# Order of the weight chunks, and the long convolution in three parts, in a gated hybrid block on eight cores

## The chip, the cores and the metric

The kernel runs on one Trainium2 chip, as one program on its 8 cores. The metric is the device time in microseconds (us) of the slowest core. The tokens are divided: each core computes 128 of the 1,024 rows of the output and reads all weights itself.

## The reference

One layer with three parallel branches, all in fp32, for 1,024 tokens of width 1,024 and a memory of 256 rows (cut to what is computed):

```
u = rmsnorm(x);  proj = u @ w_in          # 12 groups of 1,024 columns
ya = silu(z_a) * b_a * dwconv3(c_a * xin_a)            @ w_out_a
yb = val * sigmoid(gate)                                # 31 taps, causal
yb = silu(layernorm(dwconv31(yb) + bias)) * silu(z_b)   @ w_out_b
yx = silu(z_x) * softmax(q k^T) v                       @ w_out_x     # k, v = rmsnorm(mem) @ w_kv
out = rmsnorm(x + (sig(g_a)*ya + sig(g_b)*yb + sig(g_x)*yx) @ w_o)
```

## The kernel before

**Weights.** They come in 72 chunks of 1 MB (128 partitions x 2,048 fp32), in the order of `CHUNK_ORDER`; a chunk's place in it is its number here. SP loads them into 10 slots of `raw` (`load`, L423) and waits before chunk c until PE has done c-9 chunks (`chunk_done` counts them). x comes first, then chunks 0 to 2, the parameters (with the convolution's taps), chunks 3 to 7, `mem_cols` (the memory by channels), chunks 8 to 19, `mem_rows`, and the rest.

**Three kinds of chunk.** A *pair chunk* (gate, val, c_a, x_a; `whole_pair`, L1091) goes to PE as it was loaded, in fp32. It gives two blocks of 128 channels, channels on partitions, for the core's 128 tokens and those before them that the convolution needs. A *row chunk* (`part`) and a *key chunk* (`key_part`) are taken in two roundings of fp32: ACT writes the high part `w_hi` (L490, 4 slots), DVE the rest `w_lo = raw - w_hi` (L750, over raw). PE then does high by high and low by high (L1058, L1059, for keys L1103, L1104), and, once `w_lo` is there, high by low (L1064, L1110). `past(c, ahead)`, in the programs of ACT and of DVE, rounds up to chunk c + ahead, does the convolution's steps that the table `CHUNK_STEPS` gives chunk c (the first number for ACT, the second for DVE), and then waits until PE has done c. The orders of these calls are written out by hand for each engine.

**The long convolution.** 31 taps on each of 8 blocks of 128 channels of `glu`, into `conv_b`. ACT does 24 taps: tap 0 writes `conv_b` with the bias (L471, "begins" the block), each other one is a product into a slot of `tap_products` (L477). DVE adds a tap's products for four blocks at once (`add_products`, L723, 128x512), and does the other 7 taps itself as fused multiply-adds (`taps`, L738, 128x128). The blocks go in two halves of four; a half begins when its two glu pairs are done (`glu_done`), and there are four product slots. Steps begin after chunk 3 (`CONV_FROM`). All is done after chunk v part 0,1; then `ln_sum` (L921) starts the LayerNorm, and behind it stand the scaling of the scores (`prob`, L925), their peak and `exp` on ACT (L645).

**The memory.** `mem_round` on ACT (L530) and `mem_rest` on DVE (L803) split `mem_cols` into two roundings; k and v need them.

## Time and profile before

| | |
|---|---|
| Runs, median (lowest to highest of 3) | 282.56 us (282.13 to 282.61) |
| The profiled execution's own time | 282.33 us |
| Its span, slowest core (core 7) | 280.6 us; the eight cores 278.0 to 280.6 |
| Mean granted clock of PE, core 7 | 0.988 |
| Busy: PE, PE's weight loads, DVE, ACT | 265.4, 232.5, 224.6, 213.1 us |
| PE busy from 100 to 163 us | 63.00 of 63.00 us |
| Read from HBM | 79.45 MB, 285 GB/s over the span |

Times within the profile are in us from the start of the span. PE is the matrix engine, ACT the scalar engine, DVE the vector engine, SP the one that issues the loads. An entry in brackets in a row in order of time is the idle time of that engine just before it, and what ended it. A matmul's end is modelled, so chunks are measured from start to start. The clock is a share of full speed.

### The profile page before, as it was taken

What the parts mean: (1) busy time and instruction counts of PE and PEld (TensorE: products, weight loads), DVE (VectorE), ACT (ScalarE), POOL (GpSimd) and SP (SyncE); (2) the same over time, 40 slices, a digit from 0 to 9 for tenths busy, and PEclk for the clock granted to TensorE, in tenths of its full rate; (3) what the DMA queues carried; (4) which work ended last, traced back from release to release, by engine and by line L of the source; (5) the groups of instructions that cost most, each with busy time, mean ns of one, the idle gap of its engine ahead of it and who ended that gap; (6) DMA issues with size and microseconds to landing.
All of it is one profiled execution on the core that took longest, in us unless ns stands there. A gap on an engine that the chain in (4) does not pass through costs nothing.

```text
span 280.6 us, 4160 instructions; the slowest of 8 cores (278.0 to 280.6 us)
## 1 busy us (share of the span) xinstructions
PE 265.4 (95%) x1554; PEld 232.5 (83%) x1554; DVE 224.6 (80%) x263; ACT 213.1 (76%) x349; POOL 0.7 (0%) x6
## 2 busy tenths in 40 slices
PE   7899998985999899999999999999999999999992
PEld 7799996865999799999999888888887888888892
DVE  0632417888994999999889999888959999999973
ACT  2333548969999999799998995459899887767363
POOL 0000000000000000000000000000000000000000
PEclk9999999997999999999999999999999999999997
DMA  6999999999999999999999996446989999999001
GB/s 159 312 309 334 335 332 341 336 335 347 343 325 339 335 338 328 339 317 352 326 333 335 343 320 250 154 150 207 300 264 294 297 311 343 320 348 303 13 0 75
DMA packets 11540, 80.24 MB, mean 286 GB/s; under 512 B 1280, under 2 KB 1408, under 8 KB 2048
## 3 DMA queue, kind: packets, MB, share of 16 engines
q1 hardware_dynamic: 11520, 79.98, 86.4%
q8 instruction: 12, 0.20, 0.4%
q14 instruction: 8, 0.07, 0.1%
HBM read 79.45 MB, written 0.52 MB: 285 GB/s over the span
## 4 chain that ended last, share of the span: by engine, by line
PE 50%; ACT 19%; DMA 11%; DVE 10%; issue 5%; SPq 3%; DVEq 0%; ACTq 0%
PE main L1064 12%; DMA raw<-weights 11%; PE main L1058 11%; PE main L1059 11%; PE main L1091 10%; ACT w_hi L490 7%; ACT tap_products L477 6%; DVE w_lo L750 5%; SPq L423 2%; PE turn L1116 1%; ACT conv_b L663 1%; DVE conv_b L723 1%; PE main L1132 1%; PE main L1126 1%; PE main L1127 1%
## 5 line engine op out<-in xcount | busy, mean ns | idle before, releaser
L750 DVE TENSOR_TENSOR w_lo<-raw,w_hi 128x2048 fp32r<-128x2048 f32 x56 | 126.9, 2283 | 23.2 <-ACT w_hi L490 23.2
L490 ACT ACTIVATE w_hi<-raw 128x2048 fp32r<-128x2048 f32 x56 | 106.0, 1907 | 15.1 <-DMA raw<-weights 8.5
L477 ACT ACTIVATE tap_products<-glu,param 128x128 f32<-128x128 f32 x184 | 57.5, 389 | 4.0 <-DVE conv_b L723 4.0
L1091 PEld LDWEIGHTS main<-u,raw 128*128 128x128 f32 x448 | 56.0, 190 | 1.0
L1091 PE MATMUL main<-u,raw 128*128 128x130 f32 (+1 forms) x448 | 56.5, 284 | 0.0
L1058 PE MATMUL main<-w_hi,u_hi 128*128 128x512 f32 x128 | 52.2, 408 | 1.4 <-ACT w_hi L490 1.4
L1059 PE MATMUL main<-w_hi,u_lo 128*128 128x512 f32 x128 | 50.5, 394 | 0.0
L1064 PE MATMUL main<-w_lo,u_hi 128*128 128x512 f32 x128 | 35.6, 399 | 1.7 <-DVE w_lo L750 1.7
L723 DVE TENSOR_TENSOR conv_b<-conv_b,tap_products 128x512 f32<-128x512 f32 x46 | 31.6, 686 | 3.7 <-DVE conv_b L723 2.6
L1064 PEld LDWEIGHTS main<-w_lo,u_hi 128*128 128x128 f32 x128 | 23.6, 188 | 9.1 <-DVE w_lo L750 3.7
L1058 PEld LDWEIGHTS main<-w_hi,u_hi 128*128 128x128 f32 x128 | 24.0, 188 | 6.7 <-ACT w_hi L490 1.3
L1059 PEld LDWEIGHTS main<-w_hi,u_lo 128*128 128x128 f32 x128 | 24.1, 188 | 4.8
L1103 PE MATMUL main<-mem_hi,w_hi 128*128 128x256 f32 x64 | 16.5, 296 | 3.8 <-ACT w_hi L490 3.8
L738 DVE SCALAR_TENSOR_TENSOR conv_b<-glu,param,conv_b 128x128 f32<-128x128 f32 x56 | 16.3, 346 | 1.5
L1103 PEld LDWEIGHTS main<-mem_hi,w_hi 128*128 128x128 f32 x64 | 13.0, 203 | 4.3 <-issue 4.2
L1104 PE MATMUL main<-mem_lo,w_hi 128*128 128x256 f32 x64 | 16.3, 293 | 0.0
L1104 PEld LDWEIGHTS main<-mem_lo,w_hi 128*128 128x128 f32 x64 | 13.1, 204 | 0.1
L1058 PE MATMUL main<-w_hi,mem_hi 128*128 128x512 f32 x32 | 12.8, 401 | 0.0
L1059 PE MATMUL main<-w_hi,mem_lo 128*128 128x512 f32 x32 | 12.6, 395 | 0.0
L1091 PE MATMUL main<-xt_gained,raw 128*128 128x158 f32 x64 | 8.9, 299 | 0.3 <-DMA raw<-weights 0.3
L1091 PEld LDWEIGHTS main<-xt_gained,raw 128*128 128x128 f32 x64 | 8.6, 190 | 0.5 <-DMA raw<-weights 0.5
L1064 PE MATMUL main<-w_lo,mem_hi 128*128 128x512 f32 x32 | 8.8, 395 | 0.0
(174 smaller groups left out, 316.6 us busy)
## 6 DMA issues: line engine op xcount, KB each, us to landing
raw<-weights SPq DMA_DIRECT2D x72, 1024.0 KB, 11.6
mem_cols<-mem_t SPq DMA_DIRECT2D x1, 1024.0 KB, 30.9
mem_rows<-mem SPq DMA_DIRECT2D x1, 1024.0 KB, 27.1
...
```

Source lines behind the costliest of these rows:

```text
L423: sp.dma_start(raw[:, c % RAW_SLOTS, :], weights[c]).then_inc(raw_loaded[c % RAW_SLOTS], 16)
L477: act.activation(tap_products[:, g % PRODUCT_SLOTS, b, :], window, ACT.Copy, scale=weight).then_inc(tap_multiplied, 1)
L490: act.activation(w_hi[:, m % HI_SLOTS, :], raw[:, n % RAW_SLOTS, :], ACT.Copy).then_inc(hi_done, 1)
L723: dve.tensor_tensor(conv_b[:, rows, :], conv_b[:, rows, :], tap_products[:, g % PRODUCT_SLOTS, :, :], ALU.add).then_inc(tap_added, 1)
L738: dve.scalar_tensor_tensor(out=conv_b[:, c, :], in0=glu[:, c, ACT_TAPS + tap:ACT_TAPS + tap + TOK], scalar=param[:, at:at + 1], in1=conv_b ...
L750: dve.tensor_tensor(w_lo[:, n % RAW_SLOTS, :], raw[:, n % RAW_SLOTS, :], w_hi[:, m % HI_SLOTS, :].bitcast(F32), ALU.subtract).then_inc(lo_ ...
L1058: pe.matmul(into, rows_hi[:, at, rows], hi, start=at == 0, stop=False)
L1059: pe.matmul(into, rows_lo[:, at, rows], hi, start=False, stop=False)
L1064: last = pe.matmul(into, rows_hi[:, at, rows], lo, start=False, stop=at == KB - 1)
L1091: last = pe.matmul(into[:, b, :], raw[:, c % RAW_SLOTS, cols], rows[:, at, first:WIN], start=at == 0 and b == 0, stop=at == KB - 1 and b = ...
L1103: pe.matmul(into, hi, mem_hi[:, at, :], start=at == 0 and b % 2 == 0, stop=False)
L1104: pe.matmul(into, hi, mem_lo[:, at, :], start=False, stop=False)
```

## The change

`CHUNK_ORDER` begins with the eight gate and val chunks in turns, then g_a, k and z_b in another order. The convolution goes in three parts of blocks, (0,1), (2,3) and (4 to 7); a part begins with its own glu pairs, so part 0 after the first. ACT does 22 taps, DVE 9. `tap_products` holds 16 blocks, that is 8 taps' products of a part of two blocks or 4 of the last part, in the same memory. Within a part, the product of a tap waits until its slot was added; the first products of parts 1 and 2 wait until all adds of the part before are done. The step tables are new (`FIRST_STEPS` for single chunks). Chunk 0 is loaded in two halves with a semaphore each. The hand-written orders of ACT, DVE and PE follow the new chunk order; the diff leaves out the repeating waits of `multiply_taps`, `add_products` and `taps`.

```diff
-CHUNK_ORDER = ([("gate", 0, 0), ("val", 0, 0), ("gate", 0, 1), ("val", 0, 1), ("g_a", 0, 0),
-                ("gate", 1, 0), ("g_a", 0, 1), ("val", 1, 0), ("g_a", 1, 0),
-                ("gate", 1, 1), ("g_a", 1, 1), ("val", 1, 1), ("z_b", 0, 0)]
-               + [("k", 0, 0), ("z_b", 0, 1), ("k", 0, 1), ("z_b", 1, 0),
-                  ("k", 1, 0), ("z_b", 1, 1), ("k", 1, 1), ("z_a", 0, 0)]
-               + [("c_a", 0, 0), ("z_a", 0, 1), ("x_a", 0, 0), ("z_a", 1, 0),
+CHUNK_ORDER = (in_turns("gate", "val")
+               + [("g_a", 0, 0), ("g_a", 0, 1), ("k", 0, 0), ("g_a", 1, 0), ("k", 0, 1), ("g_a", 1, 1),
+                  ("z_b", 0, 0), ("k", 1, 0), ("z_b", 0, 1), ("z_b", 1, 0), ("k", 1, 1), ("z_b", 1, 1)]
+               + [("z_a", 0, 0), ("c_a", 0, 0), ("z_a", 0, 1), ("x_a", 0, 0), ("z_a", 1, 0),
                   ("c_a", 0, 1), ("z_a", 1, 1), ("x_a", 0, 1), ("b_a", 0, 0),
                   ("c_a", 1, 0), ("b_a", 0, 1), ("x_a", 1, 0), ("b_a", 1, 0),
                   ("c_a", 1, 1), ("b_a", 1, 1), ("x_a", 1, 1)]
...
-ACT_TAPS = 24
-CONV_HALVES = 2
-HALF_KB = KB // CONV_HALVES
-ACT_PRODUCTS = ACT_TAPS * HALF_KB
-OWN_TAPS = (TAPS_B - ACT_TAPS) * HALF_KB
+ACT_TAPS = 22
+PARTS = ((0, 2), (2, 4), (4, 8))
 ADDS = ACT_TAPS - 1
-PRODUCT_SLOTS = 4
-
-CONV_FROM = CHUNK_AT["val", 0, 1]
-CHUNK_STEPS = {"gate": (11, 4), "val": (11, 4), "g_a": (3, 0), "z_b": (3, 0), "k": (8, 3), "c_a": (7, 3), "x_a": (7, 3),
-               "z_a": (2, 0), "b_a": (2, 0), "q": (3, 0), "v": (4, 2)}
+ACT_PRODUCTS = [(part, tap, b) for part, (first, end) in enumerate(PARTS) for tap in range(ACT_TAPS)
+                for b in range(first, end)]
+FUSED_TAPS = [(part, tap, b) for part, (first, end) in enumerate(PARTS) for tap in range(ACT_TAPS, TAPS_B)
+              for b in range(first, end)]
+PRODUCT_BLOCKS = 16
...
+CONV_FROM = CHUNK_AT["val", 0, 0]
+CHUNK_STEPS = {"c_a": (5, 4), "x_a": (5, 4), "z_a": (2, 0), "b_a": (2, 0), "z_b": (2, 0), "k": (6, 3), "q": (4, 0),
+               "v": (10, 5)}
+FIRST_STEPS = {("gate", 0, 1): (10, 3), ("val", 0, 1): (10, 3), ("gate", 1, 0): (10, 4), ("val", 1, 0): (8, 4),
+               ("gate", 1, 1): (8, 4), ("val", 1, 1): (2, 0), ("g_a", 1, 0): (2, 0), ("g_a", 1, 1): (2, 0)}
...
 def conv_steps(c):
-    return CHUNK_STEPS.get(CHUNK_ORDER[c][0], (0, 0)) if c > CONV_FROM else (0, 0)
+    chunk = CHUNK_ORDER[c]
+    return FIRST_STEPS.get(chunk, CHUNK_STEPS.get(chunk[0], (0, 0))) if c > CONV_FROM else (0, 0)
...
+def product_slot(part, tap):
+
+    width = PARTS[part][1] - PARTS[part][0]
+    g = part * ADDS + tap - 1
+    return g % (PRODUCT_BLOCKS // width) * width
...
-        tap_products = sbuf("tap_products", [P, PRODUCT_SLOTS, HALF_KB, TOK], at=at)
+        tap_products = sbuf("tap_products", [P, PRODUCT_BLOCKS, TOK], at=at)
...
+            sp.dma_start(raw[:, 0, 0:CHUNK // 2], weights[0, :, 0:CHUNK // 2]).then_inc(first_half_loaded, 16)
+            sp.dma_start(raw[:, 0, CHUNK // 2:CHUNK], weights[0, :, CHUNK // 2:CHUNK]).then_inc(raw_loaded[0], 16)
...
+                        g = part * ADDS + tap - 1
+                        slots = PRODUCT_BLOCKS // (end - first)
+                        if c == first and tap > slots:
+                            act.wait_ge(tap_added, g - slots + 1)
+                        elif c == first and part:
+                            act.wait_ge(tap_added, part * ADDS)
...
-            gate_pair(0, 1)
-            past(pair_at("val", 0), 1)
-            gate_pair(1, 1)
-            past(pair_at("val", 1), 1)
-            row_past("g_a", 0, 0, 2)
-            gate_pair(2, 2)
+            gate_pair(0, 0)
+            past(pair_at("val", 0), 0)
+            gate_pair(1, 0)
+            past(pair_at("val", 1), 0)
+            gate_pair(2, 0)
+            past(pair_at("val", 2), 0)
+            mem_round(range(KB // 2))
+            gate_pair(3, 0)
+            mem_round(range(KB // 2, KB))
+            past(pair_at("val", 3), 1)
+            row_past("g_a", 0, 0, 1)
             row_past("g_a", 0, 1, 2)
             gate_a_rows(0)
-            past(pair_at("val", 2), 2)
-            row_past("g_a", 1, 0, 2)
-            mem_round(range(KB // 2))
-            gate_pair(3, 2)
-            row_past("g_a", 1, 1, 2)
...
-            past(pair_at("gate", 1), 1)
             dve.wait_ge(param_loaded, 16)
-            glu_pair(1, 1)
-            row_past("g_a", 0, 0, 2)
-            past(pair_at("gate", 2), 1)
+            past(pair_at("gate", 1), 0)
+            glu_pair(1, 0)
+            past(pair_at("gate", 2), 0)
+            glu_pair(2, 0)
+            mem_rest(range(KB // 2))
+            past(pair_at("gate", 3), 0)
+            mem_rest(range(KB // 2, KB))
+            glu_pair(3, 1)
+            row_past("g_a", 0, 0, 1)
             row_past("g_a", 0, 1, 2)
-            glu_pair(2, 1)
+            row_past("k", 0, 0, 2)
...
+            row_past("g_a", 1, 1, 2)
+            row_past("z_b", 0, 0, 2)
+            row_past("k", 1, 0, 2)
...
-            add_products(CONV_HALVES * ACT_PRODUCTS)
-            taps(CONV_HALVES * OWN_TAPS)
...
-                wait_loaded(pe, c)
+                if c:
+                    wait_loaded(pe, c)
+                else:
+                    pe.wait_ge(first_half_loaded, 16)
...
+                        if at == KB // 2:
+                            wait_loaded(pe, c)
...
+            pe.wait_ge(gate_done, 1)
+            whole_pair("gate", 2)
+            pe.wait_ge(glu_done, 1)
+            whole_pair("val", 2)
+            pe.wait_ge(gate_done, 2)
+            whole_pair("gate", 3)
+            pe.wait_ge(glu_done, 2)
+            whole_pair("val", 3)
             pe.wait_ge(u_lo_done, 1)
             part("g_a", 0, 0)
-            pe.wait_ge(gate_done, 1)
-            whole_pair("gate", 2)
             part("g_a", 0, 1)
-            pe.wait_ge(glu_done, 1)
...
             pe.wait_ge(gate_done, 3)
             pe.wait_ge(glu_done, 3)
             pe.wait_ge(mem_lo_done, KB)
             key_part(0, 0)
-            part("z_b", 0, 1)
+            part("g_a", 1, 0)
```

ACT, around the first rounding of the memory. Before, from the second gate pair on (`w_hi` is a rounded chunk, `tap_products` a tap's product, `mem_hi` the memory's high part, `gate` and `merged` sigmoids):

```order
L523 ACTIVATE gate<-main 128x316
L490 ACTIVATE w_hi<-raw 128x2048
L477 ACTIVATE tap_products<-glu,param 128x128 x3
L540 ACTIVATE merged<-main 128x512
L477 ACTIVATE tap_products<-glu,param 128x128 x11
L490 ACTIVATE w_hi<-raw 128x2048
L477 ACTIVATE tap_products<-glu,param 128x128 x3
L530 ACTIVATE mem_hi<-mem_cols,mem_gains 128x256 x4
L477 ACTIVATE tap_products<-glu,param 128x128 x11
```

and with the change, from the third gate pair on (a line number is 15 or 16 higher there for the same statement):

```order
L538 ACTIVATE gate<-main 128x316
L492 ACTIVATE tap_products<-glu,param 128x128 x8
L545 ACTIVATE mem_hi<-mem_cols,mem_gains 128x256 x4
L492 ACTIVATE tap_products<-glu,param 128x128 x6
L483 ACTIVATE conv_b<-glu,param 128x128 x2
L538 ACTIVATE gate<-main 128x316
L545 ACTIVATE mem_hi<-mem_cols,mem_gains 128x256 x4
L505 ACTIVATE w_hi<-raw 128x2048
L492 ACTIVATE tap_products<-glu,param 128x128 x2
L505 ACTIVATE w_hi<-raw 128x2048 x3
L555 ACTIVATE merged<-main 128x512
```

Roundings of weights stood between all of this; now the first stands behind the second half of `mem_hi`, and two products stand between it and the next three.

DVE, from the last rounding of the memory to the third w_lo, with the change:

```order
L819 SCALAR_TENSOR_TENSOR mem_lo<-mem_cols,mem_gains,mem_hi 128x256 x4
L766 TENSOR_TENSOR w_lo<-raw,w_hi 128x2048
L739 TENSOR_TENSOR conv_b<-conv_b,tap_products 128x256 x3
L812 TENSOR_TENSOR glu<-main,gate 128x316
L766 TENSOR_TENSOR w_lo<-raw,w_hi 128x2048
L739 TENSOR_TENSOR conv_b<-conv_b,tap_products 128x256
L766 TENSOR_TENSOR w_lo<-raw,w_hi 128x2048 x3
L754 SCALAR_TENSOR_TENSOR conv_b<-glu,param,conv_b 128x128 x3
```

The last three adds of part 0 and the last glu now stand between the first w_lo and the second.

DVE, around the end of the convolution, before:

```order
L750 TENSOR_TENSOR w_lo<-raw,w_hi 128x2048
L723 TENSOR_TENSOR conv_b<-conv_b,tap_products 128x512
L738 SCALAR_TENSOR_TENSOR conv_b<-glu,param,conv_b 128x128 x2
L766 TENSOR_TENSOR v_lo<-main,v_hi 128x2x512
L723 TENSOR_TENSOR conv_b<-conv_b,tap_products 128x512
L921 TENSOR_REDUCE ln_sum<-conv_b 128x128
L750 TENSOR_TENSOR w_lo<-raw,w_hi 128x2048
```

and with the change:

```order
L766 TENSOR_TENSOR w_lo<-raw,w_hi 128x2048
L739 TENSOR_TENSOR conv_b<-conv_b,tap_products 128x512 x2
L754 SCALAR_TENSOR_TENSOR conv_b<-glu,param,conv_b 128x128 x5
L782 TENSOR_TENSOR v_lo<-main,v_hi 128x2x512
L739 TENSOR_TENSOR conv_b<-conv_b,tap_products 128x512 x3
L937 TENSOR_REDUCE ln_sum<-conv_b 128x128
L766 TENSOR_TENSOR w_lo<-raw,w_hi 128x2048
```

Ahead of v_lo stands one add more and there are five taps for two; between v_lo and ln_sum stand three adds for one.

## Rows read from the trace of the kernel before

**Rows 1.** The page, busy time and share of the span of each engine.
```profile
PE 265.4 (95%) x1554; PEld 232.5 (83%) x1554; DVE 224.6 (80%) x263; ACT 213.1 (76%) x349; POOL 0.7 (0%) x6
```

**Rows 2.** Table of waits, PE's: total us, times, longest us.
```profile
PE main L1103 <- ACT w_hi L490: 3.8, 1, 3.8
...
PE main L1064 <- DVE w_lo L750: 1.7, 4, 0.9
...
PE main L1058 <- ACT w_hi L490: 1.4, 2, 1.1
```

**Rows 3.** PE in order of time: start, us; idle before it in brackets.
```profile
10.64 8.87 PE L1091 MATMUL main<-xt_gained,raw 128*128 128x158 f32 x64 [0.26 <-DMA raw<-weights]
...
27.84 0.50 PE L1058 MATMUL main<-w_hi,u_hi 128*128 128x512 f32 x1
...
30.75 4.46 PE L1091 MATMUL main<-u,raw 128*128 128x158 f32 x32
...
34.94 0.50 PE L1058 MATMUL main<-w_hi,u_hi 128*128 128x512 f32 x1
...
66.18 0.55 PE L1103 MATMUL main<-mem_hi,w_hi 128*128 128x256 f32 x1 [3.81 <-ACT w_hi L490]
...
76.03 0.28 PE L1103 MATMUL main<-mem_hi,w_hi 128*128 128x256 f32 x1
...
81.63 0.39 PE L1058 MATMUL main<-w_hi,u_hi 128*128 128x512 f32 x1
...
84.42 0.28 PE L1103 MATMUL main<-mem_hi,w_hi 128*128 128x256 f32 x1
...
99.57 0.43 PE L1058 MATMUL main<-w_hi,u_hi 128*128 128x512 f32 x1
```

**Rows 4.** Stretches: busy time by engine, granted clock, DMA share, GB/s.
```profile
66.00:70.00 4.00, 3.82 (x21) 3.85 (x22) 3.79 (x6) 4.00 (x10) 0.00 (x0) 0.60 1.02 360
70.00:100.00 30.00, 29.11 (x212) 27.11 (x211) 25.20 (x27) 29.37 (x53) 0.00 (x0) 1.00 1.00 335
```

**Rows 5.** ACT in order of time, chunk 8's w_hi and four memory blocks.
```profile
41.44 1.91 ACT L490 ACTIVATE w_hi<-raw 128x2048 fp32r<-128x2048 f32 x1 [3.73 <-DMA raw<-weights]
...
62.55 1.69 ACT L530 ACTIVATE mem_hi<-mem_cols,mem_gains 128x256 fp32r<-128x256 f32 x4
```

**Rows 6.** mem_cols: issue to landing in us, and its issue on SP.
```profile
mem_cols<-mem_t SPq DMA_DIRECT2D x1, 1024.0 KB, 30.9
...
7.70 1.49 SPq L431 DMA_DIRECT2D mem_cols<-mem_t  x1
```

**Rows 7.** Costliest groups: count | busy us, mean ns | idle before, releaser.
```profile
L750 DVE TENSOR_TENSOR w_lo<-raw,w_hi 128x2048 fp32r<-128x2048 f32 x56 | 126.9, 2283 | 23.2 <-ACT w_hi L490 23.2
...
L477 ACT ACTIVATE tap_products<-glu,param 128x128 f32<-128x128 f32 x184 | 57.5, 389 | 4.0 <-DVE conv_b L723 4.0
...
L723 DVE TENSOR_TENSOR conv_b<-conv_b,tap_products 128x512 f32<-128x512 f32 x46 | 31.6, 686 | 3.7 <-DVE conv_b L723 2.6 <-ACT tap_products L477 0.8
...
L738 DVE SCALAR_TENSOR_TENSOR conv_b<-glu,param,conv_b 128x128 f32<-128x128 f32 x56 | 16.3, 346 | 1.5
```

**Rows 8.** DVE in order of time, around ln_sum.
```profile
176.55 1.23 DVE L766 TENSOR_TENSOR v_lo<-main,v_hi 128x1024 fp32r<-128x1024 f32 x1 [1.55 <-ACT v_hi L640]
...
178.41 2.00 DVE L921 TENSOR_REDUCE ln_sum<-conv_b 128x128 f32<-128x1024 f32 x1
```

**Rows 9.** ACT in order of time, the second q_hi and the last exp.
```profile
169.87 0.60 ACT L623 ACTIVATE q_hi<-turn 128x512 fp32r<-128x512 f32 x1 [1.36 <-PE main L1064]
...
188.07 0.50 ACT L645 ACTIVATE prob<-prob,stat 128x256 f32<-128x256 f32 x1
```

**Rows 10.** PE in order of time, from the LayerNorm's mean on.
```profile
183.65 0.38 PE L1244 MATMUL turn<-ln_sum,ones 128*128 128x128 f32 x2
...
189.47 1.03 PE L1251 MATMUL turn<-ident,prob 128*128 128x128 f32 x8
...
216.24 1.20 PE L1064 MATMUL main<-w_lo,u_hi 128*128 128x512 f32 x4 [0.31 <-DVE w_lo L750]
```

More of the change, by code:

```diff
@@ L306, in build @@
         chunk_done = sem("chunk_done")
+        first_half_loaded = sem("first_half_loaded")
         xt_loaded = sem("xt_loaded")
@@ L459, in multiply_taps @@
             def multiply_taps(count):
-                for i in range(multiplied[0], min(multiplied[0] + count, CONV_HALVES * ACT_PRODUCTS)):
-                    f, (tap, b) = i // ACT_PRODUCTS, divmod(i % ACT_PRODUCTS, HALF_KB)
-                    c = f * HALF_KB + b
+                for i in range(multiplied[0], min(multiplied[0] + count, len(ACT_PRODUCTS))):
+                    part, tap, c = ACT_PRODUCTS[i]
+                    first, end = PARTS[part]
                     weight = param[:, PC_CONV_B + tap * KB + c:PC_CONV_B + tap * KB + c + 1]
@@ L467, in multiply_taps @@
                         act.wait_ge(param_loaded, 16)
-                    if tap == 0 and b == 0:
-                        act.wait_ge(glu_done, (f + 1) * PAIRS // CONV_HALVES)
+                    if tap == 0 and c == first:
+                        act.wait_ge(glu_done, end // PAIR)
                     if tap == 0:
@@ L473, in multiply_taps @@
                     else:
-                        g = f * ADDS + tap - 1
-                        if g >= PRODUCT_SLOTS and b == 0:
-                            act.wait_ge(tap_added, g - PRODUCT_SLOTS + 1)
-                        act.activation(tap_products[:, g % PRODUCT_SLOTS, b, :], window, ACT.Copy,
+                        g = part * ADDS + tap - 1
[4 more added lines that the diff above has]
+                            act.wait_ge(tap_added, part * ADDS)
+                        act.activation(tap_products[:, product_slot(part, tap) + c - first, :], window, ACT.Copy,
                                        scale=weight).then_inc(tap_multiplied, 1)
@@ L709, in add_products @@
             def add_products(products):
-                while added[0] < CONV_HALVES * ADDS:
+                while added[0] < len(PARTS) * ADDS:
                     g = added[0]
-                    f, tap = g // ADDS, g % ADDS + 1
-                    if f * ACT_PRODUCTS + (tap + 1) * HALF_KB > products:
+                    part, tap = g // ADDS, g % ADDS + 1
+                    first, end = PARTS[part]
+                    if first * ACT_TAPS + (tap + 1) * (end - first) > products:
                         break
-                    rows = slice(f * HALF_KB, (f + 1) * HALF_KB)
-                    dve.wait_ge(conv_begun, (f + 1) * HALF_KB)
-                    dve.wait_ge(tap_multiplied, (g + 1) * HALF_KB)
+                    at = product_slot(part, tap)
+                    dve.wait_ge(conv_begun, end)
+                    dve.wait_ge(tap_multiplied, first * ADDS + tap * (end - first))
                     if g:
@@ L1170, in _ @@
             key_part(0, 0)
-            part("z_b", 0, 1)
+            part("g_a", 1, 0)
             key_part(0, 1)
-            pe.wait_ge(g_a_done, 2)
-            part("z_b", 1, 0)
+            part("g_a", 1, 1)
+            pe.wait_ge(g_a_done, 1)
+            part("z_b", 0, 0)
             pe.wait_ge(gate_done, PAIRS)
```

76 lines of the change are left out of this document (32 added, 44 removed).

## The prediction

> **What bounds the kernel now.** I read the page's busy times first, then the table of waits, then TensorE (PE) in order of time, then ScalarE (ACT) and VectorE (DVE) where PE waits. PE is busy 265.4 of 280.6 us [rows 1], so a change pays only where it fills a gap of PE, and costs only where it opens one. PE waited 3.8 us for one rounded chunk w_hi, 1.4 us in two times for others, and 1.7 us in four times for a w_lo [rows 2]. All of it but 0.31 lies between 42 and 93 us: 6.6 us. There is lost clock too: after the 3.81 us wait the first matmul of 256 columns took 0.55 us [rows 3], and from 66 to 70 us the mean granted clock was 0.60 [rows 4]. That is PE at the lower of its two levels (1.2 of 2.4 GHz) for 0.8 of these 4 us, a loss of 1.6. The 0.31 comes late; a long chain on ACT and DVE stands behind it, to which I come below.
>
> What a chunk costs PE is in the starts of the same stretch: the first four pair chunks 27.84 - 10.64 = 17.2 us; a later one 34.94 - 30.75 = 4.19; a key chunk 81.63 - 76.03 = 5.60; a row chunk 84.42 - 81.63 = 2.79 [rows 3], two thirds of it (1.87) before it needs w_lo.
>
> **First part: all gate and val chunks first.** The pairs need no rounding, so PE has eight chunks in a row that wait for the weight stream alone. With half of chunk 0 landing sooner PE needn't wait its 0.26 us and starts at 10.38. The pairs end at 10.4 + 17.2 + 4 x 4.19 = 44.3. PE takes 4.2 us a pair chunk and the stream brings one in 3.13 (1.05 MB at 335 GB/s [rows 4]), so it doesn't starve; chunk 8 was rounded as it landed, at 41.44 [rows 5].
>
> But ACT's new order puts that w_hi behind the rounding of the memory. mem_cols lands at 7.70 + 30.9 = 38.6 [rows 6]. Half of its blocks take 1.6 us (four in 1.69 with their overlap [rows 5]), to 40.2, when gate pair 3 is done on PE as well (44.3 - 4.2). Then come eight tap steps at 57.5/184 = 0.31 us [rows 7], 2.5 in all, a sigmoid at 0.4 (an estimate, as one block of the memory), the other four blocks, 1.6, and w_hi, 1.9 [rows 5]: 46.6. **PE waits 2.3 us.** DVE's w_lo takes 2.28 [rows 7], to 48.9, where PE's high half ends at 48.5: 0.4 more, and the first part of g_a ends at 49.9.
>
> What is queued next matters more. ACT's next step is the first product of part 1, which by the new rule waits until all adds of part 0 are done. Three of these stand on DVE behind that w_lo. No row shows an add of 128x256. It lies between half of the 128x512 one (0.343) and all of it (0.686 [rows 7]); 128x512 takes 0.686 and a subtraction of 128x1024 1.23 [rows 8], 1.06 ns a column, which makes 0.42. I take that, nearer the lower end, since two sizes of like operations give it. An add that follows another at once also waits some 0.2 for it (2.6 us in all [rows 7]): 0.62 each. So the third ends at 50.6, two products at 51.2, and w_hi of the second part of g_a, queued behind them, at 53.1: **PE waits 3.2 us**, then 0.4 for its w_lo (55.4), and this chunk ends at 56.3. Four key and six row chunks follow without a wait, as ACT and DVE have fewer tap steps between the roundings than before (38 for 100): 22.4 + 16.8 = 39.2 us, so z_a begins at 95.5 where it was 99.57 [rows 3]. That is 4.1 us gained, if the clock holds. PE's waits of 2.3, 0.4, 3.2 and 0.4 stand within 12 us; 3.2 is nearer to the 3.8 after which the clock fell than to the 1.1 [rows 2] after which it didn't. I take one fall, which costs 1.6 less the 0.4 that PE would wait anyway. Gain: **2.9 us**. Bounds: 7.2 with half the waits and no fall, nothing with each long wait a us longer and the fall in full.
>
> The page "VectorE: DVE Perf Modes" of the Trainium skill (section on the TRN2 errata) says that an operation on SBUF pays a fixed latency whatever its size, so that many small tiles pay it often; that speaks against parts of two blocks. The rows bear it out: 0.686 less 512 x 1.06 ns leaves 0.14 us. Were cost by columns alone, an add would be 0.343 and the 3.2 us wait 0.2 shorter.
>
> **Second part: who does which tap.** ACT has 176 steps (168 products, 8 that begin a block) where it had 192 (184 and 8): 16 x 0.31 = 5.0 us less. DVE gets 16 fused taps more at 16.3/56 = 0.29 [rows 7], 4.7 us, and 42 narrow and 21 wide adds for 46 wide ones: 42 x 0.62 + 21 x 0.89 = 44.7 against 46 x 0.89 = 40.9, 3.8 more. Most of this hides. Ahead of 44 us DVE now has no weights to round. From z_a to the last q chunk PE didn't wait once, and DVE's adds and taps cost about the same there by both tables (21 x 0.89 + 24 x 0.29 = 25.7; 2 x 0.62 + 17 x 0.89 + 32 x 0.29 = 25.6). The cover is PE's own work, and it ends at v.
>
> **Third part: the v chunks, where it is not hidden.** The tables give a v chunk 10 steps and 5 taps, where it had 4 and 2. Up to ln_sum, from which the LayerNorm starts, DVE has six taps more (1.7 us), one add more ahead of v_lo (0.9) and two more behind it (1.8): 4.4. Ahead of v_lo it had idled 1.55 [rows 8]; that leaves 2.9. ACT has four steps more in the q chunks and six more in the first v chunk (3.1 us) before its second q_hi, for which it had waited 1.36 [rows 9]; so that comes 1.7 late and DVE, 0.9 late itself, may wait up to 0.8 more for it. I take 0.6. So ln_sum starts **3.5 us later, measured against PE**. Behind it on DVE stand a w_lo, the scaling of the scores and their peak, and behind these exp on ACT. PE took the mean at 183.65 [rows 10], 3.2 after ln_sum's end (178.41 + 2.00 [rows 8]), so it waits 0.3 there. It took exp's output at 189.47 [rows 10], 0.9 after that was ready (188.07 + 0.50 [rows 9]), so 2.3 more. The rest comes out at 216.24, where PE waited already and no slack is left. Cost: 3.5 us. Bounds: 1.8, if only the two adds behind v_lo count, and 5.2, if the idle time absorbs nothing.
>
> **Sum.** -2.9 + 3.5 = +0.6 us against this execution's 282.33: 282.9. It ran 0.2 below the median of the three runs, 282.56, so 283.2. From 217 us on nothing changes: all engines arrive there in the same relation as before.
>
> **Edits that I cost at nothing.** One DMA issue more on SP: SP mostly waits for free slots, ten chunks ahead; if it fell behind, chunk 0's second half, wanted at 12.6, would be late first. SP's waits themselves: slots are freed in the order in which they are filled. PSUM: each pair waits for what freed its bank a chunk or more ago. mem_rows: still behind chunk 19. In all of these the cover is PE's 4.2 us a pair chunk against the stream's 3.13.
>
> **Rivals.**
> *The v chunks absorb their work* (0.20), the faster side. The place is DVE between the last q chunk and ln_sum. For it: ACT and DVE have more of the convolution behind them when z_a begins. Against it: DVE follows PE chunk by chunk, so that a lead isn't kept. It decides from a lead of 3.5 us at the first v chunk. Time: 282.6 - 2.9 = 279.7.
> *The early waits don't come* (0.10): ACT reaches chunk 8 by 42.4, and the adds of part 0 are done before it. Against it stands the landing of mem_cols. Without the four waits, 6.3 us, and without the fall z_a begins at 89.2: 282.6 - 10.4 + 3.5 = 275.7 in full; with half of it, 278.9.
> *The clock holds* (0.17). For it: no single wait is as long as 3.8. Time: 282.6 - 4.1 + 3.5 = 282.0. The page "TensorE: Matmul & The Clock Gate" of the Trainium skill (Part 1) says that the throttled clock is the default and that activity releases it; by that rule the wait ahead of the transposes of prob, too, could bring a fall, and with both the time would be up to 284.8.
> *ACT is starved by the weight stream from c_a on* (0.12), slower yet. 18 chunks and mem_rows after 41.44, chunk 26 lands at 41.4 + 19 x 3.13 = 100.9. ACT rounds five chunks ahead and, with PE 3 to 4 us earlier, asks for it at 98 to 99. I have it catch up by the q chunks, as it has two steps fewer for each pair and row. If it stays 2 us behind, all of it reaches q_hi, v_lo and ln_sum: 285.2. That the change doesn't do what it says, its early taps waiting for one another and ending no sooner, would come out in the same place and at no less.
>
> **How the numbers follow.** My forecast has 0.41; its own range is -2.9 + 1.8 to -2.9 + 5.2, or 281.5 to 284.9. The range given adds the first rival and leaves out most of the second and the last: 279.0 to 285.0. A measurement of this kernel can tell some 0.2% (0.56 us) from no change. Faster: 0.20 + 0.10 + half of 0.17 = 0.38. Same: the other half and 0.10 of my own case, whose lower part lies there, 0.18. Slower: 0.32 and 0.12, 0.44.
>
> **What would show it.** Right: PE's waits for w_hi near 44 (2.3 us) and near 50 (3.2), with a clock under 1.0 between 46 and 57; z_a at 95 to 97; ACT's first product of part 1 waiting for an add; three adds between v_lo and ln_sum and hardly any idle time ahead of v_lo; PE waiting 2 to 3 us for exp. Wrong: z_a before 93, w_hi of chunk 8 done before 44, ACT still late by the stream at the first q chunk, or PE without a wait between 175 and 215 us.

## The result, and the profile after

The changed kernel took 284.38 us (median; 283.95 to 284.76, 4 runs) against 282.59 us (282.13 to 282.89, 4 runs) for the kernel before, run beside it: a ratio of 1.0061, 95% interval 1.0041 to 1.0080. It is slower, by some 1.8 us, more than the 0.2% that a measurement tells from nothing. The forecast was 283.2 us. The profiled execution took 283.95 us at a span of 282.2 on core 0; core 7, the slowest before, had 280.6.

The page and the table of waits of the changed kernel, the rows that answer to [rows 1] and [rows 2]:

```profile
PE 266.1 (94%) x1554; PEld 233.3 (83%) x1554; DVE 230.1 (82%) x296; ACT 209.2 (74%) x333; POOL 0.7 (0%) x6
```
```profile
PE main L1074 <- ACT w_hi L505: 5.7, 2, 2.9
...
ACT tap_products L492 <- DVE conv_b L739: 4.1, 2, 3.9
```

PE's busy time is what it was, 0.7 us more. The waits between 42 and 93 us, one of 3.8 and five of at most 1.1, became two long ones for w_hi. PE in order of time, core 0, at the two g_a chunks, at the first key chunk, at z_a, and from the LayerNorm's mean on (compare [rows 3, 10]):

```profile
47.12 0.47 PE L1074 MATMUL main<-w_hi,u_hi 128*128 128x512 f32 x1 [2.78 <-ACT w_hi L505]
...
49.36 1.20 PE L1080 MATMUL main<-w_lo,u_hi 128*128 128x512 f32 x4
53.47 0.79 PE L1074 MATMUL main<-w_hi,u_hi 128*128 128x512 f32 x1 [2.92 <-ACT w_hi L505]
...
58.75 0.41 PE L1124 MATMUL main<-mem_hi,w_hi 128*128 128x256 f32 x1
...
98.12 0.40 PE L1074 MATMUL main<-w_hi,u_hi 128*128 128x512 f32 x1
...
182.16 0.38 PE L1265 MATMUL turn<-ln_sum,ones 128*128 128x128 f32 x2
190.16 1.09 PE L1272 MATMUL turn<-ident,prob 128*128 128x128 f32 x8 [2.01 <-ACT prob L660]
...
214.29 1.20 PE L1080 MATMUL main<-w_lo,y_a_hi 128*128 128x512 f32 x4 [0.39 <-DVE w_lo L766]
```

z_a begins at 98.12 for 99.57 on core 7 before: 1.45 us ahead. The mean comes at 182.16 for 183.65, still 1.49 ahead. Then PE waits 2.01 and 0.39 us, and the lead is gone and more: the transposes of prob are at 190.16 where they were at 189.47. The first matmul of the second g_a chunk took 0.79 us where others take 0.47. Stretches of the same core, PE's busy time, granted clock, DMA share and GB/s:

```profile
48.00:54.00 6.00, 2.95 (x11) 0.86 0.96 345
54.00:60.00 6.00, 6.00 (x21) 0.57 1.01 340
60.00:70.00 10.00, 10.00 (x76) 1.00 0.99 330
```

PE was at the lower level (1.2 of 2.4 GHz) for most of 54 to 60 us, and that chunk took 58.75 - 53.47 = 5.28 us where a row chunk that waits for nothing takes 2.79. What ACT did meanwhile, in order of time:

```profile
43.49 1.69 ACT L545 ACTIVATE mem_hi<-mem_cols,mem_gains 128x256 fp32r<-128x256 f32 x4
45.08 1.89 ACT L505 ACTIVATE w_hi<-raw 128x2048 fp32r<-128x2048 f32 x1
50.92 0.69 ACT L492 ACTIVATE tap_products<-glu,param 128x128 f32<-128x128 f32 x2 [3.95 <-DVE conv_b L739]
51.52 5.50 ACT L505 ACTIVATE w_hi<-raw 128x2048 fp32r<-128x2048 f32 x3
```

ACT stood 3.95 us idle at the first product of part 1, which waits for the last add of part 0, and w_hi of chunk 9 stood behind it. DVE at the v chunks, to be held against [rows 8]:

```profile
170.40 0.68 DVE L782 TENSOR_TENSOR q_lo<-turn,q_hi 128x512 fp32r<-128x512 f32 x1
...
174.91 1.40 DVE L754 SCALAR_TENSOR_TENSOR conv_b<-glu,param,conv_b 128x128 f32<-128x128 f32 x5
176.23 1.22 DVE L782 TENSOR_TENSOR v_lo<-main,v_hi 128x1024 fp32r<-128x1024 f32 x1
177.37 0.68 DVE L739 TENSOR_TENSOR conv_b<-conv_b,tap_products 128x512 f32<-128x512 f32 x1
178.24 0.69 DVE L739 TENSOR_TENSOR conv_b<-conv_b,tap_products 128x512 f32<-128x512 f32 x1 [0.20 <-DVE conv_b L739]
179.14 0.69 DVE L739 TENSOR_TENSOR conv_b<-conv_b,tap_products 128x512 f32<-128x512 f32 x1 [0.20 <-DVE conv_b L739]
179.86 1.99 DVE L937 TENSOR_REDUCE ln_sum<-conv_b 128x128 f32<-128x1024 f32 x1
```

The idle time of 1.55 us ahead of v_lo is gone, three adds stand behind it for one, and ln_sum starts 2.30 us before PE's mean (182.16 - 179.86) where it started 5.24 before it (183.65 - 178.41): 2.9 us later against PE. v_lo waits for v_hi, which ACT writes; ACT there, first on core 7 of the kernel before, then on core 0 of the changed one:

```profile
175.42 1.03 ACT L640 ACTIVATE v_hi<-main 128x1024 fp32r<-128x1024 f32 x1 [1.99 <-PE main L1064]
```
```profile
171.85 1.86 ACT L492 ACTIVATE tap_products<-glu,param 128x128 f32<-128x128 f32 x6
173.92 1.28 ACT L492 ACTIVATE tap_products<-glu,param 128x128 f32<-128x128 f32 x4 [0.20 <-DVE conv_b L739]
175.11 1.01 ACT L655 ACTIVATE v_hi<-main 128x1024 fp32r<-128x1024 f32 x1
```

v_hi began 8.23 us before the mean (183.65 - 175.42) and begins 7.05 before it now (182.16 - 175.11); v_lo began 7.10 before it and begins 5.93 before it now. So both engines come into v_lo 1.2 us late, ACT ending v_hi at 176.12, DVE ready at 176.23 without an idle moment.

### The profile page after: what moved, and what is told of

The parts are those of the page before. It is cut to its first block, busy times and chain, and to the rows that moved or that the text cites. A ratio compares the mean times of both kernels' runs of the same rounds, so it can differ in the third digit from the quotient of the medians.

```text
span 282.2 us, 4234 instructions; the slowest of 8 cores (279.7 to 282.2 us)
## 1 busy us (share of the span) xinstructions
PE 266.1 (94%) x1554; PEld 233.3 (83%) x1554; DVE 230.1 (82%) x296; ACT 209.2 (74%) x333; POOL 0.7 (0%) x6
## 4 chain that ended last, share of the span: by engine, by line
PE 59%; DVE 19%; ACT 10%; issue 8%; DMA 2%; DVEq 1%; ACTq 0%
PE main L1112 16%; PE main L1080 11%; PE main L1074 11%; PE main L1075 10%; DVE w_lo L766 10%; DVE conv_b L739 3%; ACT w_hi L505 3%; PE main L1125 3%; PE main L1124 3%; PE main L1131 3%; DMA x_and_gains<-x_t 2%; DVE conv_b L754 1%; ACT tap_products L492 1%; ACT mem_hi L545 1%; ACT conv_b L678 1%
## 5 line engine op out<-in xcount | busy, mean ns | idle before, releaser
L492 ACT ACTIVATE tap_products<-glu,param 128x128 f32<-128x128 f32 x168 | 52.7, 390 | 5.1 <-DVE conv_b L739 4.1
L1112 PE MATMUL main<-u,raw 128*128 128x130 f32 (+1 forms) x448 | 55.8, 284 | 0.0
L1075 PE MATMUL main<-w_hi,u_lo 128*128 128x512 f32 x128 | 51.4, 401 | 0.0
L739 DVE TENSOR_TENSOR conv_b<-conv_b,tap_products 128x256 f32<-128x256 f32 (+1 forms) x63 | 32.2, 511 | 7.7 <-DVE conv_b L739 3.6
L1080 PEld LDWEIGHTS main<-w_lo,u_hi 128*128 128x128 f32 x128 | 24.4, 192 | 7.3 <-DVE w_lo L766 1.3
L754 DVE SCALAR_TENSOR_TENSOR conv_b<-glu,param,conv_b 128x128 f32<-128x128 f32 x72 | 20.6, 347 | 2.8 <-ACT conv_b L483 1.1
L1124 PE MATMUL main<-mem_hi,w_hi 128*128 128x256 f32 x64 | 15.3, 281 | 0.0
L1125 PE MATMUL main<-mem_lo,w_hi 128*128 128x256 f32 x64 | 15.2, 281 | 0.0
L1124 PEld LDWEIGHTS main<-mem_hi,w_hi 128*128 128x128 f32 x64 | 12.2, 191 | 0.2
L1125 PEld LDWEIGHTS main<-mem_lo,w_hi 128*128 128x128 f32 x64 | 12.2, 191 | 0.2
```

The costliest lines, as they stand in the source:

```text
L492: act.activation(tap_products[:, product_slot(part, tap) + c - first, :], window, ACT.Copy, scale=weight).then_inc(tap_multiplied, 1)
L739: dve.tensor_tensor(conv_b[:, first:end, :], conv_b[:, first:end, :], tap_products[:, at:at + end - first, :], ALU.add).then_inc(tap_added, 1)
L754: dve.scalar_tensor_tensor(out=conv_b[:, c, :], in0=glu[:, c, tap:tap + TOK], scalar=param[:, at:at + 1], in1=conv_b[:, c, :], op0=ALU.mul ...
L1075: pe.matmul(into, rows_lo[:, at, rows], hi, start=False, stop=False)
L1080: last = pe.matmul(into, rows_hi[:, at, rows], lo, start=False, stop=at == KB - 1)
L1112: last = pe.matmul(into[:, b, :], raw[:, c % RAW_SLOTS, cols], rows[:, at, first:WIN], start=at == 0 and b == 0, stop=at == KB - 1 and b = ...
```

## The experiments

The table gives, as means over the eight cores of each profiled execution, three stretches of PE: A from the first gate pair to the first c_a pair, B from there to the LayerNorm's mean, C from the mean to the end of the span. The ratio is to the kernel before, timed beside each kernel.

```
kernel                        A       B       C      ratio (95% interval)
before                      90.92   81.25   96.94    1
the change                  88.99   81.59  100.28    1.0061 (1.0041 to 1.0080)
before_v_late               90.72   81.24   98.85    1.0054 (1.0038 to 1.0070)
before_two_transfers        91.13   81.24   96.98    1.0018 (1.0009 to 1.0027)
one_transfer                87.51   81.30  100.17    1.0017 (1.0005 to 1.0030)
fill_waits                  91.37   81.24  100.15    1.0102 (1.0080 to 1.0123)
fill_second                 86.56   81.94  100.28    1.0021 (1.0008 to 1.0035)
products_later              84.76   84.17  100.24    1.0017 (0.9997 to 1.0036)
v_taps_early                88.14   81.30  100.15    1.0017 (0.9999 to 1.0034)
v_products_early            87.42   81.32   97.76    0.9929 (0.9912 to 0.9946)
v_early                     88.23   81.24   97.16    0.9913 (0.9886 to 0.9939)
v_early_products_later      85.05   82.73   97.49    0.9864 (0.9850 to 0.9878)
early_and_v                 85.26   81.91   97.20    0.9885 (0.9868 to 0.9903)
best_one_transfer           84.37   82.84   97.42    0.9853 (0.9840 to 0.9866)
```

By it the change gained 1.9 us in A, lost 0.3 in B, where four cores waited 0.44 to 0.60 us at the mean, and lost 3.3 in C. The kernels below take these apart. Unless said otherwise each is an edit of the changed kernel.

**v_early: the late steps, taken away.**

```diff
-CHUNK_STEPS = {"c_a": (5, 4), "x_a": (5, 4), "z_a": (2, 0), "b_a": (2, 0), "z_b": (2, 0), "k": (6, 3), "q": (4, 0),
-               "v": (10, 5)}
+CHUNK_STEPS = {"c_a": (5, 4), "x_a": (5, 4), "z_a": (3, 1), "b_a": (3, 0), "z_b": (3, 0), "k": (6, 3), "q": (4, 0),
+               "v": (4, 2)}
...
+               ("b_a", 0, 0): (3, 1), ("b_a", 0, 1): (3, 1)}
```

> The changed kernel with the v chunks' steps back at 4 products and 2 taps each, as before; the 12 products and 6 taps go to the z_b, z_a and b_a chunks. Theory (the v stage is late by the 6 taps and the added adds on DVE ahead of ln_sum): ln_sum starts about 2.9 us earlier against the end of the second v chunk, the waits of 2.01 us at the probabilities' transposes and 0.39 us at 214 us go to near 0; time 2.4 to 2.9 us less, 281.5 to 282.0 us. Rival 1 (the tables' other places are as tight, so that z_b, z_a or b_a chunks now wait for w_hi or w_lo): new waits of PE between 70 and 150 us, time about 284. Rival 2 (ln_sum is late by the order of parts, not by the steps of the v chunks): ln_sum moves by under 1 us, time 283.5 to 284.4.

279.57 us, ratio 0.9913. C fell from 100.28 to 97.16, near the 96.94 of before, and nothing was paid for it in B: PE had no wait over 0.25 us between the second g_a chunk and 211 us. The steps that were late found free time on ACT and DVE elsewhere.

**before_v_late: the same steps, put into the kernel before.**

```diff
-CHUNK_STEPS = {"gate": (11, 4), "val": (11, 4), "g_a": (3, 0), "z_b": (3, 0), "k": (8, 3), "c_a": (7, 3), "x_a": (7, 3),
-               "z_a": (2, 0), "b_a": (2, 0), "q": (3, 0), "v": (4, 2)}
+CHUNK_STEPS = {"gate": (11, 4), "val": (11, 4), "g_a": (3, 0), "z_b": (3, 0), "k": (8, 3), "c_a": (6, 2), "x_a": (6, 3),
+               "z_a": (2, 0), "b_a": (2, 0), "q": (2, 0), "v": (10, 5)}
...
+    late = {("x_a", 1, 0): (6, 2), ("x_a", 1, 1): (6, 2)}
+    return late.get(CHUNK_ORDER[c], CHUNK_STEPS.get(CHUNK_ORDER[c][0], (0, 0))) if c > CONV_FROM else (0, 0)
```

> The kernel before with 10 products and 5 taps in each v chunk, as the change has it, and 12 products and 6 taps fewer in the c_a, x_a and q chunks; everything else as before. Theory (late steps alone make the v stage late): ln_sum about 2.9 us later against PE (3 more wide adds and 6 more taps less the idle there), PE waits 2 to 2.5 us at the transposes of the probabilities, time 2.4 to 3.5 us more, 285.0 to 286.1 us. Rival (the third part's start, or ACT's products, make it, and the steps themselves are hidden): time 282.5 to 283.5 us.

1.0054, some 1.5 us, and C 1.9 us longer: less than expected, more than the rival in the mechanism, for PE waited 0.87 us at the transposes and 0.43 near 213, as the late adds would have it. So the v steps alone make over half of the 3.3 us. In before_v_late the steps ahead of v_lo just fitted into the idle time of both engines: v_hi and v_lo stood to PE's mean as in the kernel before, with 0.04 us of idle time ahead of v_hi for 1.99 and 0.06 ahead of v_lo for 1.55, and ln_sum began 3.45 us before the mean for 5.24, which is the two adds behind v_lo. In the changed kernel v_hi and v_lo are 1.2 us late as well. It gives each q chunk 4 products, where before_v_late has 2; that these 8 products, 0.3 us each on ACT, and their two adds on DVE are what moved the two is read from the rows and wasn't tried alone.

**v_taps_early and v_products_early: which of the late steps.** The first has `"v": (10, 2)` and `"z_a": (2, 1)` with a tap in two b_a chunks; the second has `"v": (4, 5)` and `"z_a": (3, 0), "b_a": (3, 0), "z_b": (3, 0)`.

> The changed kernel with 10 products and 2 taps in each v chunk: the 6 taps go to the z_a and b_a chunks, the products stay late. By the sum of the prediction the v stage's 3.5 us are 1.7 for taps, 0.9 and 1.8 for adds, less 1.55 idle, plus 0.6 for q_hi. Theory (DVE's chain of work into ln_sum is what counts, and its idle ahead of v_lo is used up): 6 taps at 0.28 us go, ln_sum starts 0.85 to 1.7 us earlier against PE, time 0.9 to 1.7 us less than the change, ratio 1.000 to 1.003. Rival (ACT's 20 products hold v_hi, and the taps are hidden by ACT): ratio 1.005 to 1.007, with DVE idle for about 1 us ahead of v_lo.

> The changed kernel with 4 products and 5 taps in each v chunk: the 12 products go to the z_b, z_a and b_a chunks, the taps stay late. Theory (both engines' work counts; the 3 adds of 0.89 us go, and v_hi is rounded earlier): ln_sum starts 2.0 to 2.7 us earlier against PE, the wait at the exponentials' transposes is under 0.5 us, ratio 0.993 to 0.998. Rival (what is late is DVE by its taps alone): ratio 1.002 to 1.004.

C is 100.15 with the taps moved away, as in the change, and 97.76 with the products moved away. Taking six taps off DVE gave next to nothing. The second kernel takes work off both engines, as the adds go with the products: twelve products of ACT and three wide adds of DVE. DVE of v_taps_early, core 4, whose mean is at 179.09:

```profile
171.71 0.61 DVE L755 SCALAR_TENSOR_TENSOR conv_b<-glu,param,conv_b 128x128 f32<-128x128 f32 x2
173.01 1.22 DVE L783 TENSOR_TENSOR v_lo<-main,v_hi 128x1024 fp32r<-128x1024 f32 x1 [0.69 <-ACT v_hi L656]
...
176.65 2.01 DVE L938 TENSOR_REDUCE ln_sum<-conv_b 128x128 f32<-128x1024 f32 x1
```

and ACT there, ahead of it:

```profile
168.79 3.20 ACT L493 ACTIVATE tap_products<-glu,param 128x128 f32<-128x128 f32 x10
171.90 1.00 ACT L656 ACTIVATE v_hi<-main 128x1024 fp32r<-128x1024 f32 x1
```

v_lo now waits 0.69 us for v_hi, and v_hi comes straight behind ten products without an idle moment. v_lo begins 6.08 us before the mean for 5.93 in the change: ACT was as late as DVE, so that taking work off DVE alone moved v_lo by 0.15 us. The same in v_products_early, core 4, mean at 179.89, ACT and then DVE:

```profile
168.41 1.26 ACT L492 ACTIVATE tap_products<-glu,param 128x128 f32<-128x128 f32 x4
171.67 1.03 ACT L655 ACTIVATE v_hi<-main 128x1024 fp32r<-128x1024 f32 x1 [1.99 <-PE main L1080]
```
```profile
171.81 1.41 DVE L754 SCALAR_TENSOR_TENSOR conv_b<-glu,param,conv_b 128x128 f32<-128x128 f32 x5
173.12 1.22 DVE L782 TENSOR_TENSOR v_lo<-main,v_hi 128x1024 fp32r<-128x1024 f32 x1
174.26 0.69 DVE L739 TENSOR_TENSOR conv_b<-conv_b,tap_products 128x512 f32<-128x512 f32 x1
174.98 2.00 DVE L937 TENSOR_REDUCE ln_sum<-conv_b 128x128 f32<-128x1024 f32 x1
```

v_hi waits 1.99 us for PE, as before the change, and begins 8.22 us before the mean. DVE still comes to v_lo without an idle moment, 6.77 before the mean (7.10 before the change), and ln_sum starts 4.91 before it: 2.6 us earlier than in the change, of which 1.8 are the two adds fewer behind v_lo. On cores 1 and 7 of this execution DVE alone was late: v_hi in time at 8.2 before the mean, v_lo without idle time at 5.0, a wait of 1.1 us for exp, and a C of 98.9 us where the other six had 97.2 to 97.8. So neither of the two kernels tells what ACT's products cost by themselves; no kernel here takes work off ACT alone. For v_taps_early the theory had the mechanism wrong: DVE idle ahead of v_lo is what its rival expected. That its ratio, 1.0017, is as the theory had it comes of a shorter A, which the section on what stays open takes up.

**products_later: the queue on ACT at 50 us.**

```diff
-               ("gate", 1, 1): (8, 4), ("val", 1, 1): (2, 0), ("g_a", 1, 0): (2, 0), ("g_a", 1, 1): (2, 0)}
+               ("gate", 1, 1): (8, 4), ("val", 1, 1): (0, 0), ("g_a", 1, 0): (4, 0), ("g_a", 1, 1): (2, 0)}
```

> The changed kernel with the two products of part 1 that wait for all adds of part 0 moved out of the last val chunk (2 steps become 0) into the second g_a tile's first chunk (2 become 4). Theory (chunk 9's w_hi stands on ACT behind two products that wait 3.95 us for DVE's adds of part 0): the wait of 2.92 us at the second g_a chunk goes, or falls under 0.5 us, w_hi of chunk 9 starts near 47 us for 51.52; with it at least part of the low clock goes. z_a starts 2.9 us earlier if the clock still falls once, up to 5.7 us earlier if it does not; time 278.7 to 281.5 us. Rival (w_hi of chunk 9 would then wait for its raw chunk from DMA, or DVE's w_lo behind the adds of part 0 takes the wait's place): the same idle under another releaser, and the time within 1 us of 284.4.

The wait of 2.92 us went, on every core; one of 1.1 us for chunk 9's w_lo took its place, and the clock was 1.00 on all cores between 44 and 70 us. A fell by 4.2 us. But B grew by 2.6: PE now waited 0.7 to 1.7 us on seven cores for the copy of the q rows on ACT near 153 to 156 us, and 1.3 us on all for ln_sum. Theory and rival were each half right.

**v_early_products_later and early_and_v: both.** The first is the sum of the two diffs. The second also rounds chunk 8 first:

```diff
             gate_pair(3, 0)
+            round_to(CHUNK_AT["g_a", 0, 0])
             mem_round(range(KB // 2, KB))
```

and the same with `split_to` ahead of `mem_rest` on DVE.

> The changed kernel with both edits: the two products of part 1 in the second g_a tile, and 4 products and 2 taps a v chunk. Each alone measured 1.0017 and 0.9913 times the kernel before, the change 1.0061. Theory A (two separate costs add up): 0.9913-0.0044 = 0.987, 278.1 us of 281.8. Theory B (PE, 5 us ahead of the change's at the c_a chunks, runs into what comes behind: w_hi waited 7.0 us for the raw chunks' transfers in products_later, DMA being busy 99% to 100% from 44 to 160 us, and PE then waits at 147 to 156 us): ratio as v_early's, 0.990 to 0.992, c_a starting at 94 to 95 us and the gain gone by 165 us.

> As v_early_products_later, and chunk 8's w_hi and w_lo ahead of the second half of mem_hi and mem_lo. Theory A (costs add up): the first wait of up to 2.78 us goes too, where a core has it, ratio 0.983 to 0.987. Theory B (what PE gains ahead of 100 us it waits for later, by the weight stream or ACT): ratio 0.990 to 0.992, the same within 0.2% as v_early.

The two costs add up: 278.12 us, 0.9864 where their sum is 0.987. PE of v_early_products_later, core 4:

```profile
45.91 0.47 PE L1075 MATMUL main<-w_hi,u_hi 128*128 128x512 f32 x1 [1.09 <-ACT w_hi L506]
...
52.33 1.20 PE L1081 MATMUL main<-w_lo,u_hi 128*128 128x512 f32 x4 [1.13 <-DVE w_lo L767]
53.37 0.28 PE L1125 MATMUL main<-mem_hi,w_hi 128*128 128x256 f32 x1
...
95.36 1.83 PE L1113 MATMUL main<-u,raw 128*128 128x130 f32 x15
...
179.07 0.38 PE L1266 MATMUL turn<-ln_sum,ones 128*128 128x128 f32 x2
184.90 1.03 PE L1273 MATMUL turn<-ident,prob 128*128 128x128 f32 x8
```

Of 5.9 us gained in A, 1.5 are given back in B, where every core waits for the q rows (1.6 us on this one) and where ACT waited for raw chunks (5.5 us in five times in the table of waits); C is 0.5 longer than before. early_and_v didn't get the third gain: with chunk 8 rounded first, mem_lo and the adds of part 0 stand ahead of chunk 9's w_lo on DVE, and PE waits 1.5 to 2.6 us there, after which the clock fell on three cores (means from 44 to 70 us of 0.93, 0.93 and 0.87).

**fill_waits and fill_second: the clock.** Matmuls of ones into a free bank, which nothing reads, ahead of both waits (20 and 22) and ahead of the second alone (12).

```diff
             part("g_a", 0, 0)
+            for _ in range(12):
+                pe.matmul(main[:, 5, 0:P], ones[:], ones[:], start=True, stop=True)
             part("g_a", 0, 1)
```

> The changed kernel with 20 matmuls of ones in a free bank ahead of the wait for chunk 8's w_hi (g_a part 0) and 22 ahead of the wait for chunk 9's (g_a part 1); the result doesn't use them. At the full clock such a matmul of two passes should take about 0.12 us (half of the 0.117 us a pass that 128x256 ones take), so they fill some 2.4 and 2.6 us of the waits of 2.78 and 2.92 us and delay nothing. Theory (the idle PE lets the clock fall, and the fall costs 2.8 us of the first part): no half-clock matmuls between 53 and 60 us, the step from g_a to k about 2.8 us earlier, the span and the time 2 to 3 us shorter, some 281.5 us. Rival (the clock falls by itself at such a place, or the fall costs nothing since PE would wait for ACT anyway, the next weights being late): time within 0.5 us of the changed kernel's, 284.4.

> The changed kernel with 12 matmuls of ones in a free bank ahead of the second g_a chunk alone: 2.78 us by the 0.232 us that one took in fill_waits, under the wait of 2.92 us, so nothing is delayed. Theory (the low clock behind this wait comes of the idle, and costs 1.6 us where it lasts 3.4 us and 2.8 us where it lasts 6.8): no matmul at half clock between 44 and 70 us on any core, k starts 10.6 us after the first g_a chunk as in fill_waits (59.67-49.07) and not 11.6 as on core 0 of the change, time 1 to 2 us less than the change's, 1.000 to 1.003 times the kernel before. Rival (the low clock comes of the first wait, or later all the same): low clock as before on some cores, time within 0.5 us of the change's, ratio 1.005 to 1.007.

fill_waits was badly sized: 40 passes took 4.63 us, not 2.4, and 44 took 5.08, so PE came to its chunks later than without them, and the kernel was slower than the change. It told what a filler costs (20 in 4.38 us from start to start, 0.22 us each) and that the clock didn't fall. fill_second, core 3, and the changed kernel, core 3, in the same stretches:

```profile
50.00:56.00 6.00, 5.55 (x34) 1.00 1.00 345
56.00:62.00 6.00, 6.00 (x52) 1.00 0.99 335
```
```profile
50.00:56.00 6.00, 3.08 (x11) 0.87 0.99 333
56.00:62.00 6.00, 6.00 (x40) 0.84 1.00 335
```

With PE busy through the wait, all eight cores had a clock of 1.00 from 44 to 70 us, and from the first g_a chunk to k took 9.7 us on each. In the change it took 11.6 on two cores (mean clock from 44 to 70 us 0.87) and 10.5 to 10.8 on six (0.93), 10.9 in the mean. So the fall comes of the idle time, and costs 1.2 us in the mean and 1.9 on core 0. The other profiled executions agree: in the five kernels with this wait of 2.92 us (the change, one_transfer, v_taps_early, v_products_early, v_early) the clock fell between 44 and 70 us on 34 of 40 cores; in the five where no wait there was over 2.0 us (fill_waits, fill_second, products_later, v_early_products_later, best_one_transfer) on none of 40. The ratio of 1.0021 agrees, but a part of it is the shorter wait ahead of the first g_a chunk in that execution.

**before_two_transfers, one_transfer and best_one_transfer: chunk 0.** The edit of the first is the part of the change's diff on `first_half_loaded`; the others take that part out of the change and of v_early_products_later.

> The kernel before with its first weight chunk in two transfers and nothing else. Theory (the first chunk's wait is at most 0.26 us on the slowest core, and PE is then held by later weights): no difference that can be measured, ratio 0.999 to 1.001. Rival 1 (the first matmuls start some tenths earlier on the cores where the chunk lands late): 0.998 to 0.999. Rival 2 (a second DMA descriptor of 0.47 us ahead of all other loads moves every later transfer): the wait ahead of the first chunk grows to 0.9 to 1.2 us on some cores, as on cores 3 and 7 of the change, ratio 1.001 to 1.003.

> The changed kernel with its first weight chunk in one transfer again, the rest of the change as it is. Theory (the two transfers cost here what they cost the kernel before, 1.0018, since the first matmuls wait for the first half on some cores: 0.90 and 1.18 us on cores 3 and 7 of the change, 1.19 us on core 5 of before_two_transfers): ratio 1.0061-0.0018 = 1.0043, and no core waits over 0.5 us for its first chunk. Rival (before_two_transfers' 0.5 us was made by chance of that execution's transfers, or the change's later waits take it up): ratio 1.005 to 1.007.

> v_early_products_later with its first chunk in one transfer. Theory: 0.9864-0.0018 = 0.9846, 277.5 us of 281.8. Rival (PE there waits at 147 to 156 us for the q rows, on six of eight cores, so that a few tenths at the start are taken up): 0.9855 to 0.987.

On the kernel before, two transfers cost 0.18%, the interval clear of nothing. PE of core 5, the slowest of that execution:

```profile
11.72 8.46 PE L1099 MATMUL main<-xt_gained,raw 128*128 128x158 f32 x61 [1.19 <-DMA raw<-weights]
```

It waited 1.19 us for its first half, as cores 3 and 7 of the change did 0.90 and 1.18, where no core of the kernel before waited over 0.42. But such waits are no mark of two transfers: with one, cores of before_v_late waited 0.96 and 0.82 us for chunk 0 and cores of best_one_transfer 1.30 and 0.96; with two, no core of products_later or early_and_v waited over 0.2. PE's first gate pair started at 10.1 us in the mean of the cores of the kernel before and of the change alike. So the 0.18% is measured and its cause is not shown. best_one_transfer, at 0.9853, is the fastest of all, but its interval takes in its twin's 0.9864.

## Where the prediction was right and where it was not

**The sum.** Forecast was 0.6 us more, measured 1.8. The parts were named with their places, waits and releasers; the first gained about 1 us less than its sum had, and the second and third came out near theirs.

**The first part.** Named rightly: both waits with their causes, w_hi of chunk 8 behind mem_hi (2.78 us against 2.3, the first mem_hi having started 0.4 later), and chunk 9's behind two products that wait for three adds (2.92 against 3.2; the third add ended at 50.9 against 50.6). The narrow add took 0.42 us and 0.62 in a row, as estimated. products_later shows the queue by taking it away. That the clock falls, and by the wait, was right too, as fill_second shows; the rival in which it holds is out.

The gain was 1.45 us on core 0 where 2.9 was forecast (z_a at 98.12, later than the 95 to 97 that were to be seen; 95.0 to 97.3 on the other cores), and 0.97 of it is only that core 0 started its first gate pair at 9.67 where core 7 had started at 10.64. The eight cores started at 10.1 in the mean in both kernels, so the 0.26 us entered for the first half's landing weren't gained. From its first gate pair to the first c_a pair core 0 took 91.25 us, core 7 before 91.76; the forecast comes to 89.1. Three terms make most of the 2.1 us. The eight pairs took 34.7 us (9.67 to 44.34) for 33.9: the sum put the later ones at 4.19 us, though its own first four took 17.2, which is 4.30 each, the same as here. The first wait was 0.5 longer. And the second g_a chunk took 5.28 us, where the sum has 3.2 and 1.2 more for the fall: without a fall it takes 3.4 (fill_second), so the fall cost 1.9. The 1.6 had been read from core 7, with a mean clock of 0.93 from 44 to 70 us; core 0 of the change had 0.87, as three cores of the kernel before also had. Over the eight cores the fall cost 1.2, as forecast, and the first wait was 1.3 instead of 2.3. That the mean of A, 88.99, is so near 89.1 comes of errors that cancel, the pairs 0.8 longer and the first wait 1.0 shorter. The gain is 1.9 nevertheless, since the kernel before had 90.92 in the mean and not core 7's 91.76.

**The second part** hid as said: PE was busy throughout from 98 to 158 us, in the change and in v_early, which puts eight products more there and four ahead of it.

**The third part.** ln_sum came 2.9 us later against PE where 3.5 was forecast, and the waits came where they were put, 2.01 us for exp (2.3 forecast) and 0.39 behind it; the 0.3 at the mean came on some other cores. B and C of the table are 3.7 longer together. The two adds behind v_lo were sized rightly, 1.8 us forecast and 1.77 measured (v_lo to ln_sum 3.63 for 1.86). Ahead of v_lo the sum had 1.7 for taps and 0.9 for an add, less 1.55 idle, and 0.6 for q_hi, 1.65 in all; v_lo came 1.17 later. The step that failed is the 0.6: q_hi was 1.2 late and not 1.7, and the second q_lo on DVE didn't wait for it (170.40 above). What the sum left out is ACT's other way into v_lo: ten products ahead of v_hi, for which ACT had idled 1.99 us, made v_hi as late as DVE itself, 1.2 us. It cost nothing on top, as the two run side by side, but it is why v_taps_early gained nothing where the sum's terms would have given 0.9 to 1.7. That the sum came near without it is in part luck, since DVE's own chain happened to be as long.

**The rivals.** The v chunks didn't absorb their work, though v_early shows that they would have without the twelve products and six taps. The early waits came. ACT starved by the weight stream is not what the change shows, but it is what products_later ran into once PE was 4 us further ahead. The further fall of the clock, behind the wait for exp, came on four cores (mean clock 0.89 from 184 to 200 us). It cost less than a fall at 50 us: C was 100.5 us on them and 100.1 on the four others, which had two waits of 0.39 and 0.33 us for w_lo from 213 to 218 us instead.

**A cost entered at nothing**: the second transfer of chunk 0. before_two_transfers took 0.5 us more than the kernel before; what makes it isn't shown. For the second half, where the prediction looked, no core waited.

## What stays open

The first wait, for chunk 8's w_hi, was 0 to 2.8 us in different executions and cores, since mem_cols landed differently: ACT's first mem_hi began at 38.0 us in the mean of the change's cores, at 37.1 in v_taps_early and at 36.6 in one_transfer. v_taps_early has both of the change's costs by its stretch C, and still a ratio of 1.0017. So a third of a per cent between kernels that were not timed side by side may come from that landing, and one_transfer, also at 1.0017, doesn't show what the two transfers cost in the change. The comparisons of 0.5% and more don't hang on it. What ACT's late products cost without their adds, and why cores 1 and 7 of v_products_early were late on DVE, is open too. Of the cores that waited some 2 us for exp, some had the second fall of the clock from 184 to 200 us and others hadn't (28 of 48 cores of six kernels had it); where that wait was at most 1.1 us, none of 64 had. What decides it wasn't found.
